# Ten instead of eight seven-product pairs in the feed-forward layers, with their input sums on VectorE

**Profiler page.** One profiled execution on the slowest core, in us unless ns is written; L12 is line 12 of the kernel. 1 busy time (PEld: TensorE's weight loads), 2 busy tenths in 40 slices (PEclk: granted clock), 3 DMA queues, 4 the chain that ended last, 5 costly groups with the idle time before them and its releaser, 6 DMA issues.

```text
span 2725.3 us, 40995 instructions
## 1 busy us (share of the span) xinstructions
PE 2683.0 (98%) x15550; PEld 2225.5 (82%) x15550; DVE 1783.5 (65%) x2625; ACT 1283.7 (47%) x2024; POOL 890.1 (33%) x751
## 2 busy tenths in 40 slices
PE   8999999999999999999999999999999999999998
PEld 6998888789888899887778998877788888777777
DVE  6874336569763587735965887348677777676664
ACT  4542232545332454223554543236655555567775
POOL 5520013136331254502833545113322222022232
PEclk9999999999999999999999999999999999999999
DMA  4343332223553325633203246322222222122222
GB/s 140 91 120 91 100 84 78 77 78 101 170 162 95 99 85 147 180 100 91 73 21 99 80 135 187 112 71 79 71 72 73 74 71 63 43 78 69 63 62 70
DMA packets 484875, 255.93 MB, mean 94 GB/s; under 512 B 17843, under 2 KB 478422, under 8 KB 484710
## 3 DMA queue, kind: packets, MB, share of 16 engines
q1 hardware_dynamic: 484534, 253.40, 32.5%
q10 hardware_dynamic: 176, 0.27, 0.0%
HBM read 251.51 MB, written 2.13 MB: 93 GB/s over the span
## 4 chain that ended last, share of the span: by engine, by line
PE 91%; DVE 6%; ACT 2%; issue 1%; POOL 1%; DMA 0%; SPq 0%; DVEq 0%; ACTq 0%; POOLq 0%
PE bank L281 61%; PE bank L978 12%; PE bank L2509 2%; DVE w_lo L267 1%; PE bank L2540 1%; PE bank L2542 1%; PE bank L2541 1%; DVE dsa_work L2191 1%; PE bank L3452 1%; PE bank L3444 1%; DVE small L2185 1%; PE bank L3477 1%; PE bank L2653 1%; PE bank L1569 1%; PE bank L1570 1%
## 5 line engine op out<-in xcount | busy, mean ns | idle before, releaser
L267 DVE TENSOR_TENSOR w_lo<-w_raw,w_hi 128x1024 fp32r<-128x1024 f32 x365 | 465.1, 1277 | 463.0 <-ACT w_hi L261 443.7
L281 PE MATMUL bank<-x_hi,w_hi 128*128 128x512 f32 x1808 | 737.4, 408 | 6.2 <-DVE w_lo L267 4.3
L281 PE MATMUL bank<-x_lo,w_hi 128*128 128x512 f32 x1808 | 707.6, 391 | 0.6 <-DVE x_lo L623 0.6
L281 PE MATMUL bank<-x_hi,w_lo 128*128 128x512 f32 x1808 | 707.8, 391 | 0.0
L261 ACT ACTIVATE w_hi<-w_raw 128x1024 fp32r<-128x1024 f32 x349 | 367.0, 1056 | 490.1 <-PE bank L281 439.8
L281 PEld LDWEIGHTS bank<-x_hi,w_hi 128*128 128x128 f32 x1808 | 340.4, 188 | 87.9 <-issue 16.8
L281 PEld LDWEIGHTS bank<-x_hi,w_lo 128*128 128x128 f32 x1808 | 340.0, 188 | 74.0
L281 PEld LDWEIGHTS bank<-x_lo,w_hi 128*128 128x128 f32 x1808 | 341.1, 189 | 68.2 <-DVE x_lo L623 3.9
L468 POOL TENSOR_TENSOR sumsq<-sumsq,sq 128x512 f32<-128x512 f32 x56 | 87.5, 1563 | 717.8 <-ACT sq L456 717.2
L281 PE MATMUL bank<-h_hi,w_hi 128*128 128x512 f32 x768 | 300.4, 391 | 0.0
L281 PE MATMUL bank<-h_hi,w_lo 128*128 128x512 f32 x768 | 299.1, 389 | 0.0
(11 more groups left out here) (541 smaller groups left out, 5075.5 us busy)
## 6 DMA issues: line engine op xcount, KB each, us to landing
w_raw<-in_ffn_wi_dram SPq DMA_DIRECT2D x176, 512.0 KB, 3.9
w_raw<-in_ffn_wo_dram SPq DMA_DIRECT2D x64, 512.0 KB, 3.6
w_raw<-in_ada_w_dram SPq DMA_DIRECT2D x48, 512.0 KB, 4.8
w_raw<-in_a_w_in_dram SPq DMA_DIRECT2D x48, 512.0 KB, 4.0
w_raw<-in_b_w_in_dram SPq DMA_DIRECT2D x32, 512.0 KB, 4.1
w_raw<-in_ffn_wo_dram SPq DMA_DIRECT2D x32, 384.0 KB, 3.1
w_raw<-in_even_w_in_dram SPq DMA_DIRECT2D x16, 512.0 KB, 4.0
w_raw<-in_a_w_out_dram SPq DMA_DIRECT2D x16, 512.0 KB, 3.5
```

The source lines that it names most:

```text
L267: dve.tensor_tensor(w_lo[s][:], w_raw[raw_of(b) % RAW][:], w_hi[s][:].bitcast(F32), ALU.subtract).then_inc(w_lo_done, 1)
L281: mm = pe.matmul(out, lhs[:, w], rhs(kt), start=first and kk == 0 and m == 0, stop=last and kk == len(kts) - 1 and m == 2)
```

**Old kernel.**

| what | value |
|---|---|
| median of 3 runs | 2726.05 us (2725.29 to 2726.29) |
| the profiled execution's own time | 2727.1 us |
| its span, first to last instruction | 2725.3 us |
| mean granted TensorE clock | 0.997 of full |
| TensorE matmul busy | 2683.0 us, 98% |
| VectorE busy | 1783.5 us, 65% |
| ScalarE busy | 1283.7 us, 47% |
| GpSimd busy | 890.1 us, 33% |

**Reference program.**

```python
def swiglu(x, wi, wo):
    gate, up = jnp.split(x @ wi, 2, axis=-1)
    return (jax.nn.silu(gate) * up) @ wo

for li in range(DEPTH):                                   # DEPTH = 2
    h = h + 0.5 * swiglu(rms_norm(h, ffn1_norm[li]), ffn1_wi[li], ffn1_wo[li])
    ...                                                   # a mixer
    h = h + 0.5 * swiglu(rms_norm(h, ffn2_norm[li]), ffn2_wi[li], ffn2_wo[li])
```

**Patch.** The section begins at pair 4 and holds ten pairs, 4 to 13. The four input sums are made by VectorE (`sum_dve`) instead of GpSimd, two of them between pair 0's `product` and `low`, two between pair 1's. All eight `x_part` instructions stand before pair 0's `gate`, where four stood behind pair 0's `product` and four behind pair 1's. VectorE's list for pairs 0 to 3 is written out in `seven_dve`; `turn` is not used ahead of the section any more. On GpSimd `both` 1 stands ahead of `low` 0 and `all` 0, and `both` 1 and later wait also for the `three` before. On ScalarE `part_act` 0 and 1 follow pair 1 directly with 2 and 3. Two waits that keep results from being written over quarters still in use move with the pairs (`OWN_FIRST`, `OWN_LAST`).

```diff
-SEVEN_AT, SEVEN_N, OWN_LAST = 6, 8, 3
+SEVEN_AT, SEVEN_N, OWN_LAST, OWN_FIRST = 4, 10, 5, 1
...
-                    if ahead and turn0 and s:
-                        part_act(act, f, 0)
-                        part_act(act, f, 1)
...
-                    if f in SEVEN and turn0 == 0:
-                        parts_dve(dve, f, gain, range(4 * s, 4 * s + 4))
-                    if f in SEVEN and turn0 == 1 and s:
-                        part_dve(dve, f, 0)
...
-        def parts_pool(pool, f):
...
-            pool.wait_ge(part_made, KT * SEVEN.index(f) + KT // 2)
-            pool.tensor_tensor(s12, b11, b12, ALU.subtract).then_inc(part_added, 1)
...
+        SUMS = ((S12, B11, B12, ALU.subtract), (S22, B22, B12, ALU.subtract), (S11, S22, B11, ALU.add), (S21, S11, B21, ALU.subtract))
+
+        def sum_dve(dve, f, m):
+
+            if m < 2:
+                dve.wait_ge(part_made, KT * (SEVEN.index(f) + 1))
+            else:
+                dve.wait_ge(part_added, 4 * SEVEN.index(f) + m)
+            dst, x, y, op = SUMS[m]
+            dve.tensor_tensor(dst, x, y, op).then_inc(part_added, 1)
...
+            part_act(act, f, 0)
+            part_act(act, f, 1)
             part_act(act, f, 2)
             part_act(act, f, 3)
             silu(0)
...
+            split(3)
+            parts_dve(dve, f, gain, range(KT))
             gate(0)
-            part_dve(dve, f, 1)
+            split(4)
             up(0)
             product(0)
+            sum_dve(dve, f, 0)
+            sum_dve(dve, f, 1)
+            low(0)
+            gate(1)
+            split(5)
+            up(1)
+            product(1)
+            sum_dve(dve, f, 2)
+            sum_dve(dve, f, 3)
+            low(1)
+            split(6)
+            gate(2)
+            part_dve(dve, f, 0)
+            split(7)
+            up(2)
+            part_dve(dve, f, 1)
+            product(2)
             left_dve(dve, f, 0)
             part_dve(dve, f, 2)
-            low(0)
-            gate(1)
+            low(2)
+            gate(3)
+            part_dve(dve, f, 3)
             both_dve(dve, f, 0)
+            own_dve(dve, f, 0)
             row_dve(dve, f, 0)
-            own_dve(dve, f, 0)
-            part_dve(dve, f, 3)
-            up(1)
+            up(3)
             both_dve(dve, f, 1)
             own_dve(dve, f, 1)
             low_dve(dve, f, 0)
             left_dve(dve, f, 1)
-            product(1)
+            product(3)
...
             if n:
                 pool.wait_ge(both_lo, c)
+                pool.wait_ge(three_added, c)
...
-            parts_pool(pool, f)
-            for n in range(2):
-                both_pool(pool, f, n)
-                three_pool(pool, f, n)
-                low_pool(pool, f, n)
-                if n == 0:
-                    all_pool(pool, f, 0)
+            both_pool(pool, f, 0)
+            three_pool(pool, f, 0)
+            both_pool(pool, f, 1)
+            low_pool(pool, f, 0)
+            all_pool(pool, f, 0)
+            three_pool(pool, f, 1)
+            low_pool(pool, f, 1)
```

More of the change, by code:

```diff
@@ L113, in seven_col @@
 def seven_col(n):
-    return {SEVEN_AT - 2: 12, **{SEVEN_AT - 1 + k: 4 + (4 + k) % 8 for k in range(8)}}.get(n, n)
+    return {SEVEN_AT: 12, **{SEVEN_AT + 1 + k: 4 + (4 + k) % 8 for k in range(8)}}.get(n, n)
 def first_and_second_block(nc, a, out):
@@ L846, in ffn_dve @@
             if f in SEVEN:
-                for k in range(SEVEN_AT // 2 - 1):
-                    turn(4 * k, 4, k, 0, False)
-                seven_dve(dve, f)
+                seven_dve(dve, f, gain)
                 k = (SEVEN_AT + SEVEN_N) // 2
@@ L919, in first_and_second_block @@
         PARTS = ((1, T2), (0, T2), (0, T1), (1, T1))
-        def parts_pool(pool, f):
-            c = 4 * SEVEN.index(f)
-            b11, b12, b21, b22 = (quarter(x_part, k, t) for k in range(2) for t in (T1, T2))
-            s11, s12, s21, s22 = (quarter(x_sum, k, t) for k in range(2) for t in (T1, T2))
-            pool.wait_ge(part_made, KT * SEVEN.index(f) + KT // 2)
-            pool.tensor_tensor(s12, b11, b12, ALU.subtract).then_inc(part_added, 1)
-            pool.wait_ge(part_made, KT * (SEVEN.index(f) + 1))
-            pool.tensor_tensor(s22, b22, b12, ALU.subtract).then_inc(part_added, 1)
-            pool.wait_ge(part_added, c + 2)
-            pool.tensor_tensor(s11, s22, b11, ALU.add).then_inc(part_added, 1)
-            pool.wait_ge(part_added, c + 3)
-            pool.tensor_tensor(s21, s11, b21, ALU.subtract).then_inc(part_added, 1)
+        B11, B12, B21, B22 = (quarter(x_part, k, t) for k in range(2) for t in (T1, T2))
+        S11, S12, S21, S22 = (quarter(x_sum, k, t) for k in range(2) for t in (T1, T2))
+        SUMS = ((S12, B11, B12, ALU.subtract), (S22, B22, B12, ALU.subtract), (S11, S22, B11, ALU.add), (S21, S11, B21, ALU.subtract))
[6 more added lines that the diff above has]
+            dve.tensor_tensor(dst, x, y, op).then_inc(part_added, 1)
         def fourths(buf):
@@ L1235, in h_lo_dve, with seven_dve @@
             dve.tensor_tensor(h_lo[:, h], prod[(SEVEN_AT + n) % 2][:], h_hi[:, h].bitcast(F32), ALU.subtract).then_inc(h_ready, 1)
-        def seven_dve(dve, f):
+        def seven_dve(dve, f, gain):
             b0, t0 = BASE[f"ffn{f}"]
-            o0 = 2 * SEVEN_AT - 4
-            pair = FT * f + SEVEN_AT - 1
-            def gate(s):
-                o = o0 + 2 * s
-                dve.wait_ge(block_done, SPLIT + b0 + o + 1)
-                dve.tensor_tensor(gate_s[s][:], bank[(t0 + o) % BANKS][:], rstd[:], ALU.mult).then_inc(tile_free, 1)
-            def up(s):
-                o = o0 + 2 * s + 1
-                dve.wait_ge(block_done, SPLIT + b0 + o + 1)
-                dve.tensor_tensor(prod[s][:], bank[(t0 + o) % BANKS][:], rstd[:], ALU.mult).then_inc(tile_free, 1)
-            def product(s):
-                dve.wait_ge(silu_done, pair + s)
-                dve.wait_ge(tile_free, BANKS + t0 + o0 + 2 * s + 2)
-                dve.tensor_tensor(prod[s][:], prod[s][:], gate_s[s][:], ALU.mult).then_inc(prod_done, 1)
-            def low(s):
-                h = col(seven_col(SEVEN_AT - 2 + s))
-                dve.wait_ge(h_hi_done, pair + s)
-                dve.tensor_tensor(h_lo[:, h], prod[s][:], h_hi[:, h].bitcast(F32), ALU.subtract).then_inc(h_ready, 1)
-            split_lo(dve, b0 + 2 * SEVEN_AT - 1)
@@ new lines, in split, with gate, up @@
+            def split(o):
+                split_lo(dve, b0 + o)
+            def gate(k):
+                dve.wait_ge(block_done, SPLIT + b0 + 2 * k + 1)
+                dve.tensor_tensor(gate_s[k % 2][:], bank[(t0 + 2 * k) % BANKS][:], rstd[:], ALU.mult).then_inc(tile_free, 1)
+            def up(k):
+                dve.wait_ge(block_done, SPLIT + b0 + 2 * k + 2)
+                dve.tensor_tensor(prod[k % 2][:], bank[(t0 + 2 * k + 1) % BANKS][:], rstd[:], ALU.mult).then_inc(tile_free, 1)
@@ new lines, in product, with low @@
+            def product(k):
+                dve.wait_ge(silu_done, FT * f + k + 1)
+                dve.wait_ge(tile_free, BANKS + t0 + 2 * k + 2)
+                dve.tensor_tensor(prod[k % 2][:], prod[k % 2][:], gate_s[k % 2][:], ALU.mult).then_inc(prod_done, 1)
+            def low(k):
+                h = col(seven_col(k))
+                dve.wait_ge(h_hi_done, FT * f + k + 1)
+                dve.tensor_tensor(h_lo[:, h], prod[k % 2][:], h_hi[:, h].bitcast(F32), ALU.subtract).then_inc(h_ready, 1)
@@ L1298, in seven_dve @@
                 all_dve(dve, f, n)
-                if n == OWN_LAST:
+                if n == OWN_LAST - 2:
                     own_dve(dve, f, 3)
@@ L1304, in seven_dve @@
                 if n == 1:
-                    low(1)
+                    low(3)
                 if n >= 2:
```

6 lines of the change are left out of this document (2 added, 4 removed).

**Effect.** Change in run time: +0.25%.

The changed kernel takes 2731.96 us (median of 11 runs, 2730.86 to 2735.99) against 2726.05 us before (11 runs). The ratio is 1.0025, with a 95% interval of 1.0016 to 1.0035: slower by 5.9 us. The interval lies wholly above 1, so the loss is real, but it reaches to both sides of 1.002, the 0.2% that the prediction took as its line. The forecast was 2730.6, inside 2721 to 2737. The profiled execution of the changed kernel took 2732.65 us, with a span of 2730.9; the one before had 2725.3.

A forecast was written before the change was run, and what follows sets the result against it. TensorE sets the pace, with VectorE only just in time in the section. -6.4 (gain) + 7.6 (entries) + 3.35 (layer 0) = +4.55 us on 2727.1 gives 2731.65, a median near 2730.6; range 2721 to 2737.

The forecast's parts named there:

- The gain: In the section, two more seven-product pairs in each of four layers save 0.80 us each, 6.4 us in all.
- The walk to `both` 0: Layer 1's entry: VectorE's steps from 559.98 against TensorE's deadlines, with `both` 0 done at 592.0 and the section due at 592.39.
- The turn with `three` 0: Layer 1's entry: GpSimd's `three` 0, released by `left` 0, runs to 589.1 and holds up VectorE's `low` 2 to 589.7.
- 1.9 more a layer: At the section's third group, TensorE loses some 2.3 us instead of 0.4; 7.6 us in four layers.
- The rival that GpSimd goes first: At the entry, GpSimd's `both` 1 precedes VectorE's `own` 0: 1.15 us later a layer, 2735.2 us; chance 0.23.
- Layer 0: VectorE starts later against TensorE there: 1.5, 0.6 and 1.25 us lost ahead of blocks 4, 5 and 6, 3.35 together.
- from there the layer goes as the others: Layer 0, behind the 3.35 us lost ahead of blocks 4 to 6: the same course as in the other layers.
- Nothing elsewhere: Outside these places nothing gained or lost: GpSimd's removed sums, 14 us a layer, were off the path; loads keep enough room.
- The relief rival: VectorE enters the section ahead and its three breaks close, up to 1.45 us a layer; half taken, 2718.8 us; chance 0.15.
- The 16.7 us of gaps: In the kernel before, VectorE's list from 559.98 to `both` 0's end: 34.7 us of steps in 51.4 us.
- the rival that the sums find gaps: At the entry, GpSimd's five sums fall beside gates and ups, costing only layer 0's 1.5 + 0.6: 2721.8 us; chance 0.20.
- The balance that the argument draws: Against the gaps rival: VectorE's new list up to `both` 0 has 29.6 us of steps in 32.4 us.

The follow-up runs named there:

- e1: The kernel before with only the four input sums moved from GpSimd to VectorE: 2724.14 us, ratio 0.9997.
- e8: The changed kernel again with no edit, measured and profiled a second time: 2731.75 us, ratio 1.0024 against the kernel before.
- e9: The changed kernel with ScalarE's high part of `own` 0 ahead of `row` 0's: 2730.67 us, ratio 1.0018 against the kernel before.
- e4: The changed kernel with GpSimd's `low` 0 and `all` 0 behind `both` 1's low part, and ScalarE's first copy ahead of `low` 0's high part: 2733.39 us.
- e11: e10 with `t_lo` 3 behind `low` 0, ahead of `left` 1, and pair 3's product behind `join` 0: 2732.53 us, ratio 1.0026 against the kernel before.
- e12: e10 with `left` 1's low part ahead of `low` 0's, and `t_lo` 3 and pair 3's product behind `join` 0: 2731.93 us.
- e6: The changed kernel with the edits of e4 and e5 together: 2743.84 us, ratio 1.0065 against the kernel before.
- e5: The changed kernel with `t_lo` 1 and 3 behind `left` 1 instead of ahead of `both` 0: 2738.63 us, ratio 1.0047 against the kernel before.
- e10: e9 with VectorE's `w_lo` moved forward as in e7, and GpSimd's `all` 0 behind `both` 1's low part: 2728.43 us, ratio 1.0015 against the kernel before.
- e3: The changed kernel with `gate` 0 and `w_lo` 4 ahead of the eight `x_part`: 2731.08 us, ratio 1.0025 against the kernel before.
- e7: e6 with `w_lo` 4, 5 and 6 moved forward on VectorE and ScalarE's high part of `own` 0 ahead of `row` 0's: 2741.48 us.

**Why the forecast held, and where it did not.**

**The gain** was right: 10.08 us a pair, unbroken, in the added pairs. Layer 1's section is 106.73 us long instead of 84.61: two pairs of 10.08 and 1.96 more at the third group.

**The walk to `both` 0** was right in method and, up to `three` 0, in its steps. Shifted by the 3.61 us by which VectorE starts later in this execution, `w_lo` 4 was put to end at 571.8 (571.85), the first two sums at 575.4 (575.43), `w_lo` 5 at 577.8 (577.8), low 1 at 582.2 (582.2), and `w_lo` 6, held up by `both` 0 on GpSimd, at 584.6 (584.5). The price of a sum, 1.14 a step from the nearest row, was exact. The turn with `three` 0 was misplaced: it was to hold up low 2 by 1.2 us. In fact `three` waited out t_lo 2 and low 2 both (2.81 us in all) and held up t_lo 3 by 0.5. So `both` 0 ended at 594.87, 0.7 us earlier than walked, and ScalarE's high part of `own` 0, which stands behind row 0's and so behind `three`, was the later of the two. That is the 0.91 us of idle time, which the walk did not have. A third error stands behind these. The walk starts from 559.98, and in layer 1 of the kernel before VectorE starts 3.39 us behind the last matmul of the mean, where it is 3.03 or 3.04 in its layers 2 and 3 and in the changed kernel's layers 1 to 3. So in the changed kernel TensorE's deadlines lay 0.35 us later against VectorE than walked, and the low part of `both` 1 ended 0.37 later (601.38, where 597.4 + 3.61 is 601.01). The errors cancelled: 2.3 us lost at the third group, 2.30 measured; 1.9 more a layer, 1.97 measured. That VectorE is some 2 us late was rightly worked out; that the figure holds to the tenth is luck.

**The rival that GpSimd goes first** happened, in layers 0, 1 and 3: `both` 1 started at 595.10, `own` 0 at 595.77. Its price of 1.15 us did not come on top, since `both` 0 was 0.7 earlier than in the walk. In layer 2 of the first profile VectorE went first. There the third group lost 1.45 instead of 2.30, and 0.63 and 0.25 opened behind: 0.46 us against 0.37 in the end. Which engine has the first turn decides where TensorE waits and hardly how long. The blocking itself is in every trace: 1.29 becomes 2.27, 1.21 becomes 2.31, and gates and ups, which read PSUM, stay at 0.68. The Trainium skill's page "SBUF — State Buffer" gives it in "Who interferes with whom" as an exclusive lock on ports that VectorE shares with GpSimd, which a VectorE instruction with two SBUF inputs and a GpSimd instruction that reads SBUF contend for; these figures agree.

**Layer 0** is the step that was mis-sized. 1.5 + 0.6 + 1.25 = 3.35 us were forecast ahead of blocks 4 to 6; 1.51 + 0.91 + 1.11 = 3.53 were measured. But the step "from there the layer goes as the others" was wrong: VectorE was late at the second group too (0.46 and a slow matmul, where I had 0.5 spare), and the third lost 2.47. Layer 0 cost 4.9 us instead of 3.65. This 1.25 is nearly all of the difference between the forecast's 4.55 and the 5.9 measured. The chance of 0.40 for slower than 0.2% stood beside one of 0.45 for no change; the time fell just on the other side of the line.

**Nothing elsewhere** held for GpSimd's removed sums (e1) and for the loads. Not foreseen was that TensorE's clock can be halved at a break: it cost 1.4 us in layer 3 of one profile and nothing in layers 1 to 3 of e8, with the same breaks. It makes single executions differ by what a layer gains.

**The relief rival** fell. In the changed kernel `t_lo` 3 stands ahead of the section and no input sum is on GpSimd, and the two later breaks of layer 1's section are there all the same:

```profile
623.40 20.58 PE bank L968 x168
...
644.03 55.16 PE bank L968 x456
```

They are 0.18 and 0.21 us from start to start, where they were 0.18 and 0.20. In e1, too, the three breaks of the section are where and as long as they were.

**The 16.7 us of gaps** in the rival that the sums find gaps were a misreading. They are 9.1 us of idle time and 7.6 us of waits for GpSimd sums (e1, above), and 5.5 of these waits come from the four input sums, which the change takes off GpSimd. The balance that the argument draws, 29.6 us of steps in 32.4, doesn't rest on it.

**What the experiments add** is why none of the orders tried brings the gain home. In layers 1 to 3 the two pairs save 1.6 us. By the steps of the walk VectorE has 32.4 us for the list that had 51.4. What is not done by then is done in the first two pairs, where VectorE has little room: closing the third group's break by 1.3 to 2.0 us opened 0.8 (e9), 1.8 (e4), 1.9 (e11, e12) or 4.7 (e6) behind it; in e5 0.7 closed and 2.4 opened. At best (e9, e10) a layer comes out even. Layer 0, where VectorE starts a block later and TensorE had no slack to lose, pays 4.4 us in the best case. Moving `w_lo` forward (e3, e10) moved its waits; what made its third group start earlier was own 0's turn (e9, 1.4 us), work put off (e4 and e5, 1.6 and 1.5) or both (up to 3.4, in e7), and what was put off was missing behind. Whether a list for layer 0 of its own, with the section at pair 6, would leave the rest at no change was not tried.

**What to carry to other kernels.**

A scheme that saves time on the bound engine also takes away the time in which another engine prepared it. Walk the preparing engine's list against the bound engine's deadlines, instruction by instruction, and count its gaps before and after; here 9.1 us of idle time and 7.6 of waits for GpSimd in a layer became 0.2 and 1.6 (layer 1), and the 6.4 us gained became a loss of 5.9. Count idle time and stretched instructions apart: the second kind may go by itself when the other engine's work is moved. When such a list has no gap, moving work behind the first wait moves the wait: sum the breaks over the whole stretch until the engine has caught up, not at the place that was mended. And walk the first layer, with its later start, on its own.
